# Merge gates computed in the projection stage and kept in device memory; merge and output projection in one block

## The edit

All 16 gate tiles become tiles of the projection stage, behind its last q tile; their sigmoids are stored to a tensor `merge_gates` in device memory, one tile at a time. The prompt rows and `cmp_w1` are loaded, and the first gather of the compressed cache is issued, while gate tiles run; in the compression stage the split of `cmp_w1` is reordered over ACT, POOL and DVE. Key and value tokens get separate places, by which sample 6's gather needs no wait for sample attention's first products. Prompt attention no longer loads x back; in its block POOL splits the first two tiles of branch weights and half of the gMLP branch's activations. The stages merge and output projection become one block: it loads the gates through three buffers, makes 16 branch tiles in alternating banks, splits the attention output and the merged tensor on the way, and goes on with `w_out`.

```diff
-        k.WB = place("WB", "E", [P, 2, 4, P], F32R, 4 * N)
+        k.WB = place("WB", "Z", [P, 2, 2, 4, P], F32R, 11040)
...
-        k.kvtok = k.Z[:, 0:9 * KV].rearrange("p (t f) -> p t f", f=KV)
+        k.VT = k.Z[:, 0:9 * 256].rearrange("p (t r f) -> p t r f", r=2, f=P)
+        k.KS = k.Z[:, 9 * 256:9 * KV].rearrange("p (t r f) -> p t r f", r=4, f=P)
...
+        k.gates = nc.dram_tensor("merge_gates", (P, 16 * N), F32, kind="Internal").ap()
...
-        k.cmp_past = [k.ONr[:, 0:4096], k.Hr[:, 0:4096]]
-        k.w1 = k.CW[:].rearrange("p (kv c m) -> p kv c m", kv=2, c=16)
+        k.cmp_past = [k.Z[:, 2304:6400], k.Hr[:, 0:4096]]
+        k.w1 = k.ONr[:, 0:4096].rearrange("p (kv c m) -> p kv c m", kv=2, c=16)
...
-        k.past = [k.Z[:, 13104:17200], k.Z[:, 6912:11008]] + k.past + k.past[0:2]
+        k.past = [k.Z[:, 17232:21328], k.Z[:, 6912:11008]] + k.past + [k.Z[:, 2304:6400], k.past[0]]
...
-        merge(k)
-            out_projection(k)
+            merge_out(k)
@@ project @@
+        SG = k.E[:, 4096:4096 + N]
...
-                 + [("q", 0), ("gm", 0), ("gm", 1), ("q", 1), ("gm", 2), ("gm", 3), ("q", 2), ("q", 3)])
+                 + [("q", 0), ("gm", 0), ("gm", 1), ("q", 1), ("gm", 2), ("gm", 3), ("q", 2), ("q", 3)]
+                 + [("g", i) for i in range(16)])
...
+                    a = {"kv": KV0 + i * P, "gate": GATE0, "v": V0 + i * P, "u": U0 + i * P, "g": (GB0, GA0)[i // 8] + (i % 8) * P}[kind]
                     sp.dma_start(k.W[:, x, :, :], weight(w, a)).then_inc(k.wfull[x], 16)
...
+                if tiles[j] == ("q", 2):
+                    sp.wait_ge(v_ready, 1)
+                    sp.dma_start(out["gm_v"], k.vtok[0:B, TT, :]).then_inc(v_stored, 16)
+                if tiles[j] == ("g", 1):
+                    sp.wait_ge(mm_done, at["gm", 3] + 1)
+                    sp.wait_ge(v_stored, 16)
+                    sp.wait_ge(k.kv_stored, 11 * 16)
+                    for dst, src in prompt_rows(k):
+                        sp.dma_start(dst, src).then_inc(k.prompt_in, 16)
+                    sp.wait_ge(gated, NG)
+                    sp.wait_ge(smp, NG)
+                    for i, n in enumerate("kv"):
+                        sp.dma_start(k.w1[:, i], g[f"cmp_w1_{n}"].rearrange("(c p) m -> p c m", p=P)).then_inc(k.w1_in, 16)
...
+            sp.wait_ge(g_stored, 16 * 16)
...
-
-            pool.wait_ge(gated, NG)
-            pool.wait_ge(smp, NG)
-            gather_rows(k, pool, 0)
+                if tiles[j] == ("g", 3):
+                    pool.wait_ge(k.kv_stored, 11 * 16)
+                    gather_rows(k, pool, 0)
...
+                    elif kind == "g":
+                        nc.scalar.activation(SG, SG, ACT.Sigmoid).then_inc(acted, 1)
+                        act.wait_ge(acted, acts.index(x) + 1)
+                        act.dma_start(k.gates[:, i * N:(i + 1) * N], SG).then_inc(g_stored, 16)
...
+                elif kind == "g":
+                    if i:
+                        dve.wait_ge(g_stored, 16 * i)
+                    else:
+                        dve.wait_ge(v_stored, 16)
+                    nc.vector.tensor_tensor(tokens(SG), src, r, ALU.mult).then_inc(acc_free, 1)
@@ compress @@
+            pool.wait_ge(k.w1_in, 32)
+            nc.gpsimd.tensor_copy(k.w1h[:, 1], k.w1[:, 1]).then_inc(w1_hi_v, 1)
             gather_rows(k, pool, 1)
...
+            act.wait_ge(k.w1_in, 32)
+            nc.scalar.activation(k.w1h[:, 0], k.w1[:, 0], ACT.Copy).then_inc(w1_hi_k, 1)
             high(0, 0)
             high(0, 1)
-            act.wait_ge(k.w1_in, 32)
-            for i in range(2):
-                nc.scalar.activation(k.w1h[:, i], k.w1[:, i], ACT.Copy).then_inc(w1_hi, 1)
             regroup(0)
...
-                if s == 0:
-                    for i in range(2):
-                        dve.wait_ge(w1_hi, i + 1)
+                    if s == 0 and q % 4 == 3:
+                        i = q // 4
+                        dve.wait_ge((w1_hi_k, w1_hi_v)[i], 1)
                         nc.vector.tensor_tensor(k.w1l[:, i], k.w1[:, i], k.w1h[:, i].bitcast(F32), ALU.subtract).then_inc(w1_lo, 1)
@@ sample_attention @@
-            for b in (2, 3, 5):
+            for b in (2, 3, 5, 6):
                 gather_past(k, pool, b)
-            for b in (6, 7):
-                pool.wait_ge(pv_done, 1)
-                gather_past(k, pool, b)
+            pool.wait_ge(pv_done, 1)
+            gather_past(k, pool, 7)
@@ prompt_attention @@
-            sp.dma_start(xr[:, 0:4 * N], k.kept[:, 0:4 * N]).then_inc(x_back, 16)
-            sp.dma_start(k.kvtok[:, 0:8, 256:384], weight(k.g["w_in"], GB0)).then_inc(k.first_in, 16)
-            sp.dma_start(k.kvtok[:, 0:4, 512:640], weight(k.g["w_branch_gm"], 0)).then_inc(k.first_in, 16)
+            for m in range(2):
+                sp.dma_start(k.first_w[:, m], weight(k.g["w_branch_gm"], m * P)).then_inc(k.first_in, 16)
             sp.wait_ge(k.first_in, 32)
             sp.wait_ge(k.og_back, 32)
-
-            sp.wait_ge(pv_done, S // 2 - 1)
-            sp.dma_start(xr[:, 4 * N:5 * N], k.kept[:, 4 * N:5 * N]).then_inc(x_back, 16)
-
-            sp.wait_ge(pt_done, g0[S - 1])
-            sp.dma_start(xr[:, 5 * N:8 * N], k.kept[:, 5 * N:8 * N]).then_inc(k.x_last, 16)
...
+                if s in (10, 14):
+                    m = (s - 10) // 4
+                    pool.wait_ge(k.first_in, 32)
+                    nc.gpsimd.tensor_copy(k.WB[:, m, 0], k.first_w[:, m]).then_inc(wb_hi, 1)
+                    pool.wait_ge(wb_hi, m + 1)
+                    nc.gpsimd.tensor_tensor(k.WB[:, m, 1], k.first_w[:, m], k.WB[:, m, 0].bitcast(F32), ALU.subtract).then_inc(k.first_split, 1)
+                if s in (18, 22):
+                    c = (s - 18) // 4
+                    pool.wait_ge(k.og_back, 32)
+                    nc.gpsimd.tensor_copy(k.HL[:, c, :], k.OG[:, c, :]).then_inc(og_hi, 1)
+                if s in (26, 30):
+                    c = (s - 26) // 4
+                    pool.wait_ge(og_hi, c + 1)
+                    nc.gpsimd.tensor_tensor(k.OGL[:, c, :], k.OG[:, c, :], k.HL[:, c, :].bitcast(F32), ALU.subtract).then_inc(k.first_split, 1)
@@ merge and out_projection: replaced by merge_out @@
+        raw_in, gate_in = st.sems("raw_in_0 raw_in_1"), st.sems("gate_in_0 gate_in_1 gate_in_2")
...
+        tiles = [(j, m) for j in (1, 0) for m in range(8)]
+        parcels = [16 * (u // 2) if u < 8 else 48 + 32 * (u // 2 - 3) for u in range(16)]
...
+            for u, (j, m) in enumerate(tiles):
+                if u in (8, 9, 10):
+                    sp.wait_ge(gated, u - 2)
+                elif u > 10:
+                    sp.wait_ge(merged, u - 10)
+                elif u > 2:
+                    sp.wait_ge(gated, u - 2)
+                sp.dma_start(SG[:, u % 3, :], k.gates[:, u * N:(u + 1) * N]).then_inc(gate_in[u % 3], 16)
+                if u >= 2:
+                    if u >= 4:
+                        sp.wait_ge(bw_done, u - 3)
+                    if j == 0:
+                        for gr in range(2):
+                            sp.dma_start(raw_w(u)[gr * HD:(gr + 1) * HD], nsa[gr][:, :, m * P:(m + 1) * P]).then_inc(raw_in[u % 2], 16)
+                    else:
+                        sp.dma_start(raw_w(u), weight(g["w_branch_gm"], m * P)).then_inc(raw_in[u % 2], 16)
+                if u == 6:
+                    sp.dma_start(k.W[:, 0, 0:8, :], weight(g["w_out"], 0)).then_inc(k.wfull[0], 16)
+            sp.wait_ge(bw_done, 14)
...
+            for u in range(2, 16):
+                pool.wait_ge(raw_in[u % 2], parcels[u])
+                pool.wait_ge(branch_done, u - 1)
+                nc.gpsimd.tensor_copy(k.WB[:, u % 2, 0], raw_w(u)).then_inc(bw_hi, 1)
+                pool.wait_ge(bw_hi, u - 1)
+                nc.gpsimd.tensor_tensor(k.WB[:, u % 2, 1], raw_w(u), k.WB[:, u % 2, 0].bitcast(F32), ALU.subtract).then_inc(bw_done, 1)
+                if u == 13:
+                    pool.wait_ge(k.wfull[0], base[0] + 16)
...
+            for u, (j, m) in enumerate(tiles):
+                if u < 2:
+                    pe.wait_ge(k.first_split, 4)
+                else:
+                    pe.wait_ge(bw_done, u - 1)
+                    pe.wait_ge(gated, u - 1)
+                for c in range(4):
+                    if m == 0 and (j == 0 or c >= 2):
+                        pe.wait_ge(b_lo, c - 1 if j else 3 + c)
+                    for part, src in ((0, high[j]), (0, low[j]), (1, high[j])):
+                        for n in range(NT):
+                            last = nc.tensor.matmul(acc[:, u % 2, n, 0:NW], k.WB[:, u % 2, part, c, :], src[:, c, n * NW:(n + 1) * NW],
+                                                    start=(c == 0 and part == 0 and src is high[j]), stop=(c == 3 and part == 1))
+                last.then_inc(branch_done, 1)
             for m in range(8):
+                pe.wait_ge(split_done, m + 1)
+                if m < 2:
```

(133 more changed lines are left out.)

169 lines of the change are left out of this document (11 added, 158 removed).

## The program it belongs to

```python
    h = rms_norm(x, ln_mix_pre)
    z = h @ w_in
    ...
    q, cmp, slc, win, gate, uv, mg = jnp.split(z, np.cumsum(sizes)[:-1].tolist(), axis=-1)
    ...
    o_nsa, win_state = attend(q, gate, cmp, slc, win)
    u, v = jnp.split(jax.nn.gelu(uv), 2, axis=-1)
    v = layer_norm(v, gm_ln_g, gm_ln_b)
    o_gm = u * chunk_spatial_mix(v, gm_ws, gm_bs)
    g_a, g_b = jnp.split(jax.nn.sigmoid(mg), 2, axis=-1)
    mixed = (g_a * (o_nsa @ w_branch_nsa) + g_b * (o_gm @ w_branch_gm)) @ w_out
    x = x + rms_norm(mixed, ln_mix_post)
```

## The kernel as it stood

| what | value |
|---|---|
| time, median of three runs | 2084.31 us |
| time of the profiled execution | 2085.08 us |
| its span | 2083.3 us |
| granted TensorE clock, mean over the span | 0.968 |
| PE busy | 1978.4 us (95%), 14428 matmuls |
| DVE / ACT / POOL busy | 830.7 / 649.5 / 797.8 us |
| first and last low part of h in the projection stage (DVE, line 531) | 24.5 and 38.2 us |
| first and last low part of h in the merge stage (DVE, line 531) | 788.5 and 803.2 us |

### Profiler output for the unedited kernel

How to read it: one execution, slowest core, us unless ns; L and a number is a source line. 1 busy time by engine, 2 the same in 40 slices (tenths; PEclk the granted TensorE clock), 3 DMA queues, 4 the chain that set the end, 5 groups by cost and what they waited for, 6 DMA issues and landing times. The chain is left out here.

```text
span 2083.3 us, 35246 instructions
## 1 busy us (share of the span) xinstructions
PE 1978.4 (95%) x14428; PEld 1888.9 (91%) x14428; DVE 830.7 (40%) x1562; ACT 649.5 (31%) x1166; POOL 797.8 (38%) x639
## 2 busy tenths in 40 slices
PE   7999989987799998999989899999999999999999
PEld 6999989964678888999989789999999999999699
DVE  4003533333778874113240358333333420322633
ACT  5111034433577773010021324323323410201423
POOL 2222400001454554332333216767777743332130
PEclk9999989987999999999999899999999999999899
DMA  7233374344200002111123121223232332422112
GB/s 248 62 92 121 67 262 163 122 164 183 97 2 2 1 2 86 47 46 41 46 66 112 31 112 62 76 76 106 96 119 63 107 98 88 125 80 71 41 41 82
DMA packets 168156, 182.62 MB, mean 88 GB/s; under 512 B 21176, under 2 KB 151810, under 8 KB 165154
## 3 DMA queue, kind: packets, MB, share of 16 engines
q1 hardware_dynamic: 162034, 131.48, 20.4%
q0 software_dynamic: 2304, 33.56, 4.1%
q10 hardware_dynamic: 3696, 15.86, 2.0%
HBM read 148.12 MB, written 36.94 MB: 89 GB/s over the span
## 5 line engine op out<-in xcount | busy, mean ns | idle before, releaser
L607 POOL CAST WS<-W 128x1024 fp32r<-128x1024 f32 (+1 forms) x87 | 97.2, 1117 | 547.8 <-PE proj_acc L599 147.5
L2531 PE MATMUL banks<-ZR,WR 128*128 128x258 f32 x1976 | 294.5, 284 | 0.6 <-POOL WR L2452 0.6
L2531 PEld LDWEIGHTS banks<-ZR,WR 128*128 128x128 f32 x1976 | 262.6, 190 | 0.8 <-POOL WR L2452 0.8
L609 POOL TENSOR_TENSOR WS<-W,WS 128x1024 fp32r<-128x1024 f32 (+1 forms) x87 | 215.3, 2474 | 7.0
L2452 POOL TENSOR_TENSOR WR<-WQ,WR 128x512 fp32r<-128x512 f32 x114 | 172.2, 1518 | 99.3 <-ACT WR L2684 99.3
L2531 PE MATMUL banks<-HH,WR 128*128 128x258 f32 x1216 | 203.1, 284 | 2.3 <-issue 2.3
L2810 DVE TENSOR_TENSOR E<-E,banks 128x516 f32<-128x516 f32 x133 | 92.0, 692 | 237.6 <-PE banks L2531 234.7
L599 PE MATMUL proj_acc<-HH,WS 128*128 128x344 f32 x912 | 174.2, 323 | 7.9 <-DVE HL L531 7.9
L2531 PEld LDWEIGHTS banks<-HH,WR 128*128 128x128 f32 x1216 | 170.9, 191 | 2.5 <-issue 2.5
L599 PEld LDWEIGHTS proj_acc<-HH,WS 128*128 128x128 f32 x912 | 148.9, 189 | 8.7 <-issue 6.3
L599 PE MATMUL merge_acc<-HH,WS 128*128 128x344 f32 x768 | 146.5, 323 | 7.2 <-DVE HL L531 7.1
(11 more groups left out here) (506 smaller groups left out, 4145.5 us busy)
## 6 DMA issues: line engine op xcount, KB each, us to landing
W<-in_w_in SPq DMA_DIRECT2D x30, 512.0 KB, 3.9
gated_values<-E ACTq DMA_DIRECT2D x22, 516.0 KB, 2.9
WQ<-in_w_ffn_up SPq DMA_DIRECT2D x38, 256.0 KB, 2.9
WQ<-in_w_ffn_gate SPq DMA_DIRECT2D x38, 256.0 KB, 3.2
W<-in_w_ffn_down SPq DMA_DIRECT2D x16, 384.0 KB, 3.2
W<-in_w_ffn_down SPq DMA_DIRECT2D x16, 320.0 KB, 3.0
kept_x<-Z SPq DMA_DIRECT2D x1, 4128.0 KB, 13.3
Z<-kept_x SPq DMA_DIRECT2D x1, 4128.0 KB, 13.6
```

The costliest lines, as they stand in the source:

```text
L607: k.nc.gpsimd.tensor_copy(k.WS[:, ws, 0, 0:nk, :], w).then_inc(hi_done, 1)
L609: k.nc.gpsimd.tensor_tensor(k.WS[:, ws, 1, 0:nk, :], w, k.WS[:, ws, 0, 0:nk, :].bitcast(F32), ALU.subtract).then_inc(split_done, 1)
L2531: last = nc.tensor.matmul(acc[:, b + h, 0:QN], k.WR[:, RING[j], part, c, :], src[:, c, h * QN:(h + 1) * QN], start=(c == 0 and part == 0 a ...
```

## Forecast, written ahead of the run

PE was taken to bound the kernel, with only time around stage boundaries to win. The terms 7.5 + 4.3 + 6 + 3 + 6 - 3 summed to 24 us saved, so 2060 us, range 2049 to 2071.

## On the chip

Run time went down by 0.57%.

The kernel after the change takes 2073.1 us (median, 2072.45 to 2074.98) beside 2084.75 us before (2084.01 to 2089.04 in the same comparison): a ratio of 0.9943, 95% interval 0.9933 to 0.9954, or 11.7 us less. Forecast were 24 us less, 2060 us, with 2049 to 2071 as the range: the direction came, and about half of the size. The profiled execution has a span of 2070.6 us, against 2083.3.

What follows compares the result with a forecast made beforehand.

Steps and rivals of the forecast that it cites:

- PE bounds the kernel: Wherever the change acts: PE is the limit, no matmul goes away, only waits and half-clock matmuls around stage boundaries can be won.
- the gate tiles cost the same in another stage: Projection stage: gate tiles cost what they cost in merge, 0.155 us a matmul, as PE is as dense there.
- The boundaries around merge: Output projection's start, branch switch and merge's start: waits and thin stretches of PE claimed to go, 7.5, 4.3 and 6 us.
- start of the output projection: One stretch holds 85 matmuls in place of 129; in one block nearly all of that loss goes, 7.5 us.
- switch between branches: Switch from one branch to the other in merge: 101 matmuls in place of 129, 4.3 us, all gone.
- start of merge: PE's 7.1 us wait for low parts of h goes, a new block costs about 1.9; with half-clock time, 6 us.
- Storing and reloading the gates stays hidden: Gate stores and loads: each has a whole tile's time and should stay hidden, so nothing was charged.
- Early loads for compression win 3 us: Compression, `cmp_w1`: the 3.8 us wait before its first products shrinks by about 3.
- The early gather of cached rows for sample 6 wins 6 us: Sample attention: of 10.3 us waiting for cached rows, the 6.1 us wait goes with sample 6's early gather.
- POOL gets eight operations ... I charge 3 us: Prompt attention: transposes already wait on POOL 4.7 us, in eight waits of at most 1.0; added operations charged 3 us.
- its way to a slower kernel: 16 branch tiles wait about 2 us each, POOL delays attention 8 us: 2097 us; chance of slower 0.03.

## Looking back

### Why the prediction was right in its direction and wrong in its size

**Main cause of the outcome.** The kernel got 11.7 us faster, because PE's pauses and thin stretches around merge and the output projection went (18.5 us) and sample attention got shorter (8.9 us), and it got only half of the forecast gain, because prompt attention grew from 256.2 to 268.3 us and the last gate's store added 3.6 us ahead of compression. Attention grew by where eight operations were put on POOL. Six of them, up to 2.39 us long, ran while DVE copied queries (the other two, 0.6 us each, ended just before), and DVE's copies, 0.27 us at the shortest, lasted up to 2.18 us (1.09 before the change). With the same operations put two turns of the attention loop later, away from the copies, attention took 257.0 us and the kernel 2064.0 us.

**The forecast that PE bounds the kernel and the gate tiles cost the same in another stage: right.** The projection stage grew by 182.0 us for 16 tiles of 72 matmuls, 0.158 us each, beside the 0.155 us that the forecast took from merge.

**The boundaries around merge (start of the output projection 7.5, switch between branches 4.3, start of merge 6, in all 17.8 us): right as a sum.** Measured, from attention's last matmul to the output projection's last, 18.5 us less beside the moved gates. The wait at the new block was 1.5 us, forecast 1.9; no run took the three apart.

**Storing and reloading the gates stays hidden: right for 15 stores and all loads, wrong for one.** The last gate of the projection stage had no next tile to hide under, and the block's end waited for its store: PE's pause ahead of compression was 5.6 us in place of 1.9. With a q tile put behind the gates it was 1.9 again and the kernel took 2069.5 us in place of 2073.1, that is 3.6 less. The forecast spoke of a tile's time for each store and did not ask what stands behind the last.

**Early loads for compression win 3 us: too much.** The wait of 3.8 us before compression's first products is gone and the first of them starts 4.6 us behind the stage's first transposes, before 6.8, but the whole stage was only 1.2 us shorter. The granted clock was low there in both kernels, 0.50 in the 5 us in which the first products start; work that moved forward by 2.2 us at that clock is worth 1.1 us at the full one, which is an estimate that no run tested. In 20 us of the kernel after the change that hold it the granted clock is 0.53:

```profile
460.00:480.00 20.00, 19.17 (x110) 18.98 (x108) 11.20 (x16) 9.93 (x17) 2.91 (x3) 0.53 0.91 321
```

**The early gather of cached rows for sample 6 wins 6 us: right.** With it late again the kernel took 2080.0 us, 6.9 more. In the two profiles sample attention differs by 8.9 us; that stretch took 95.3 to 99.3 us in six kernels in which its code was the same, so the profile's figure, from the shortest of the six, has some luck in it.

**"POOL gets eight operations ... I charge 3 us": the step that failed.** It was a term of the sum that came out at 12.1, because the mechanism behind it was another. The charge was read from PE's waits on POOL before the change, eight of at most 1.0 us, and the forecast named no path by way of DVE. POOL's queue had the slack: with the work in 32 quarters, one behind each turn of the attention loop, attention took 257.6 us while POOL was busy 2.7 us longer; whole but two turns later, 257.0. What had none was DVE, held up where it meets a long POOL operation. DVE was busy 7.1 us longer, all of it in the two operations that prepare queries, and DVE leads to POOL's next scaling and by it to PE: at one such place the copies took 3.29 us and PE waited 2.46, and with the added operation moved away 1.39 and 0.59. Not all went by POOL: of the 6.4 us that PE idled longer, 2.1 are waits on DVE directly (2.6 to 4.7 us). The other 5.7 of the 12.1 us are longer matmuls, at a mean granted clock of 0.96 in place of 0.99. No run timed a POOL operation against a single DVE copy by themselves; that the one holds the other is read from their times in the trace, and from what came of moving them apart. The Trainium skill, "SBUF — State Buffer", section "Who interferes with whom", says that one of DVE's two pairs of ports is shared with GpSimd (POOL), and that when DVE runs in a mode that uses both pairs, whoever issues first holds the shared one for a whole instruction while the other "fully blocks"; it names `tensor_scalar` among the DVE operations that can enter such a mode. This case's trace agrees: the two copies (`tensor_scalar`) that began at 815.09 us, beside a POOL operation from 814.73 to 817.12 and its successor to 818.23, ended at 818.38.

**The sum.** 17.8 for the boundaries (18.5 measured), 6 for the gather (6.9 by the time, 8.9 by the profile), 3 for compression (1.2), less 3 for POOL (12.1), less nothing for the last store (3.6). With both of the losses mended (the POOL work in quarters and a q tile last) the kernel took 2059.0 us, against 2060 forecast. That it comes so close is partly luck: compression won less than forecast, the boundaries and the gather somewhat more, and the quartered POOL work cost 1.4 us in attention where 3 were charged. The range, 2049 to 2071, had no room for a delay in attention of 8 us or more, which the forecast named only in its way to a slower kernel.

### What to carry to other kernels

Before work is put on an engine because it is half idle, look at what its neighbour runs in the same microseconds: an added operation can cost more by the instructions of DVE that it meets than by its own queue, and moving it by two turns of the loop, or cutting it, gave 9 us back here. Where a tensor is stored tile by tile under the next tile's matmuls, put a tile last that is stored nowhere. When a wait is put down to an engine, look at whether that engine was itself waiting: here PE waited for POOL, POOL for DVE, and DVE for an older POOL operation. The length of a wait alone doesn't show which link is late: POOL's wait for DVE was 2.4 us with and without the loss, and only the same instructions in two kernels, the copies at 3.29 and 1.39 us, showed it.

### What the runs showed of the hardware

A DVE copy with a scale, 64 x 256, float32 into fp32r, lasted 273 ns at the shortest and up to 2181 ns beside POOL operations, with its median at 838 ns in the change, 291 ns before it and 292 ns with the added POOL operations two turns of the loop later. Beside POOL's own scalings it was longer too: with the added operations moved away a copy that began at 811.97 us, beside a scaling from 811.66 to 812.90, took 1.08 us, and before the change the longest was 1086 ns. The fused DVE operation of the same 64 x 256 shape with two tensor inputs was held in the same way, 418 ns at the shortest and 1312 at the longest in the change, 423 at the longest with them shifted. A pause of PE of 2.5 us inside attention was followed by 3 us at a granted clock of 0.54, and over the whole of attention 6.4 us more of idleness came with 12.1 us more of time, so the pauses cost nearly twice their length.
